# A decoder layer on eight cores: low parts of weights moved from GpSimd to VectorE, x loaded ahead of weights, the norm's root moved

## The chip, the cores and the metric

The kernel runs on all 8 cores of one Trainium2 chip. Every core runs the same program on its own 128 rows of the 1024 tokens and computes for itself what it needs of the other rows; the cores exchange nothing. The metric is the device time in microseconds (us) of the slowest core. In the texts PE is TensorE, ACT is ScalarE, DVE is VectorE, POOL is GpSimd and SP is SyncE, as in the profile.

## The reference

```
a = rms_norm(x, norm_mix_pre);  proj = a @ w_in          # queries, keys and values of all branches, gates
# 8 heads: compressed blocks of keys, 8 selected blocks of 64 keys, window of 512 keys; 8 heads: window of 128 with sinks
o_nsa = g0 * o_cmp + g1 * o_selected + g2 * o_window;  o_swa = banded_attention(...)
h = x + rms_norm(concat(o_nsa, o_swa) @ w_out, norm_mix_post)
u = square(relu(rms_norm(h, norm_mlp_pre) @ w_up))       # 1024 -> 4096
out = h + rms_norm(u @ w_down, norm_mlp_post)            # 4096 -> 1024
```

D_MODEL and SEQ are 1024, a head has 64 columns, all inputs are float32.

## The kernel before

**Split products.** A float32 product is made of three passes of PE in the type fp32r: every operand is split into a high part (`w_hi`, `x_parts`, `m_hi`, `u_hi`: a copy by ACT that rounds) and a low part (operand minus high part, by DVE or POOL), and PE adds high x high, low x high and high x low (`three`, L708 to L710; `kv_product`, L721, in the start). Weights come from HBM in pieces of 128x1024 (512 KB) into `raw` buffers, loaded by SP in the order of the list `RAW`; ACT and DVE prepare them in the order of the list `PREPARE` (start) and of a planned order (attention). A piece has a number m: 0 to 15 are columns of w_in (`Kc`, `Kw`, `Ks`, `Q1`, `Q0`, `Kl`), from `PAIR_O` on w_out, from `PAIR_MLP` on w_up and w_down. `BY_POOL` lists the pieces whose low part POOL makes (L1596): the first four of w_out and the first six of the MLP.

**Start.** PE accumulates seven results at once (`FIRST`): four products `kv` (transposed keys and values of the compressed branch, 128x512 each) and three `unit`s (rows of tokens by two 256-column blocks). Both need x transposed, times the norm's gain, in 8 chunks k. The outer loop takes k = 0 to 3 (`N_OUTER` = 4) for all seven results, and then each result takes its k = 4 to 7 by itself. The norm's factor is applied afterwards: ACT squares each chunk, DVE adds the squares (`sq_sum`), and PE sums them over partitions with a matmul by ones (L765), for one half of the tokens after result n = 1 and for the other half after n = 2, into the same bank, so that the second sum waits for ACT to have taken the root of the first (`s_std`, L1078). DVE then makes the reciprocal (`all_factors`, L1316), multiplies the first kv result (`kv_rows(0)`, L1309), makes the second reciprocal, and takes eight diagonals (L1324), which releases `s_rstd`. The eighth result of PE (`SUMS_BANK`, the unit `Kw` of tile 3) lies in the bank of the sums and waits for `s_rstd`; ACT's `z_b` and `v` wait for it too. In DVE's order the low parts of the four `Q1` pieces, of the gate's weights (`gw_lo`, L1298) and `nsink` (L1300) stand ahead of `all_factors(0)`.

**Attention.** The order of PE, ACT, DVE, POOL and SP from about 89 us to the end of w_out is written by `plan()`: a list scheduler with a cost for each operation and, for each kind, a number in `later` that is added to its possible start when the next operation is picked. PE has products by the `Kl` pieces (`piece`), scores (L910, L911), transposes of probabilities (`turn`, L932), products by v (`weigh`, L948, L949) and products by w_out (`project`; the first eight split, the last eight in plain float32, L960). DVE takes scores out of PSUM with the mask and a row minimum (`take`, L1405); ACT does exp (L1141) and the high part of each transposed tile (`pt_hi`), DVE its low part (`pt_lo`, L1469), POOL scales probabilities (L1566, L1575). Both the scores of the last block and w_out's product use PSUM banks 0 to 3: the product has banks 0 and 1, and `project` waits for `s_sc` to count all of `ITEMS`, that is, for the last `take`.

**Post-norm, MLP, end.** After w_out's product ACT squares it and takes the root, DVE makes the reciprocal (`row_rstd`) and the matrix `diag` (identity times that factor, L1502), and PE transposes x and the product at once (L984). The MLP is 16 stages of 24 matmuls of 128x512; a ring of 8 places holds high and low parts. At the end DVE writes columns 256 to 511 and 512 to 1023 of y (L1547), while ACT scales columns 0 to 255 (`junk`) and POOL adds h to them (L1605); SP stores the three pieces.

Of the kernel before, what the change touches and what calls it, by code (L numbers as in the profile page):

```python
# [19 lines left out]
ALU = mybir.AluOpType  # L20
ACT = mybir.ActivationFunctionType
AX = mybir.AxisListType

P = 128
# [36 lines left out]
BY_POOL = [*range(PAIR_O, PAIR_O + 4), *range(PAIR_MLP, PAIR_MLP + 6)]  # L61
# [10 lines left out]
RAW = ([("x", 0), ("w", 0), ("w", 1), ("w", 2), ("x", 1), ("x", 2), ("x", 3), ("w", 3), ("x", 4), ("w", 4), ("w", 5), ("x", 5), ("x", 6), ("x", 7)]  # L72
# [122 lines left out]
def layer(nc, xT, x_own, weights, w_gate, first_in, gains, w1, w2, pe_in, sinks, consts, out):  # L195
    SL = [float(s) for s in slopes()]
    ctx = ExitStack()
    with ctx:
# [167 lines left out]
        s_d, s_o, s_op, s_out = sem("down_ready"), sem("out_ready"), sem("out_ready_by_pool"), sem("out_stored")  # L366
        s_ys = sem("first_columns_scaled")
# [79 lines left out]
        def plan():  # L447
# [23 lines left out]
            def needs(what, n):  # L471
# [72 lines left out]
            def cost(what, n):  # L544
                if what == "scores":
                    return 450 if ITEMS[n][1] is None else 0.84 * width(item_b[n]) + 10
# [6 lines left out]
                if what == "scale":  # L553
                    b, j = n
                    return 1.8 * SEQ + 50 if BLOCKS[b][0] == "cmp" else (HPG if j is None else 1) * (0.833 * width(b) + 244)
                if what in ("hi", "lo", "weigh") and BLOCKS[step_b[n]][0] == "cmp":
                    return {"hi": 264, "lo": 335, "weigh": 860}[what]
                if what == "project":
                    return 680 if n < 8 else 915
                return {"gain_product": 2400, "turn_keys": 430, "keys_hi": 600, "keys_lo": 660, "piece": 1440, "a_hi": 1600, "a_lo": 540, "load": 1500, "w_hi": 1000, "w_lo": 1200, "pool_lo": 2400, "turn": 430, "weigh": 430,  # L560
# [11 lines left out]
            while left:  # L572
# [20 lines left out]
                free[e] = done[(w, n)] = start + cost(w, n)  # L593
# [14 lines left out]
        N_OUTER = 4  # L608
        STORED = [slice(0, 256), slice(256, COLS), slice(COLS, D_MODEL)]
        BEGIN = {("x", 0): COLS, ("w", 0): FIRST_W}  # L610
        PREPARE = []
        for item in RAW[:RAW_NO["x", OWN] + 1]:
            PREPARE.append(item)
            PREPARE += [("square", 0)] if item == ("w", 0) else [("square", item[1])] if item[0] == "x" and item[1] else []
        PREPARE += [("w", PAIR["Q1", p]) for p in range(4)]
# [9 lines left out]
        def _(sp):  # L625
# [69 lines left out]
            for n, cols in enumerate(STORED[1:]):  # L695
                sp.wait_ge(s_o, n + 1)
                sp.dma_start(out[:, cols], y[:, cols]).then_inc(s_out, 16)
            sp.wait_ge(s_op, 1)
            sp.dma_start(out[:, STORED[0]], y[:, STORED[0]]).then_inc(s_out, 16)
# [4 lines left out]
        def _(pe):  # L704
# [247 lines left out]
            def project(n):  # L952
# [13 lines left out]
                pe.wait_ge(s_sc, len(ITEMS))  # L966
# [66 lines left out]
        def _(act):  # L1033
# [26 lines left out]
            copy(w_hi[PLACE[0]][:, 0, 0:FIRST_W], first_w[:, 0:FIRST_W]).then_inc(s_w0h, 1)  # L1060
# [182 lines left out]
            act.wait_ge(s_yl, 1)  # L1243
            act.wait_ge(s_rn, 3)
            copy(junk[0][:, STORED[0]], y[:, STORED[0]], scale=stat[:, 2:3]).then_inc(s_ys, 1)


        @block.vector
        def _(dve):
# [30 lines left out]

            dve.wait_ge(s_x0h, 1)
# [220 lines left out]
            TS(diag[:], ident[:], stat[:, 0:1], None, ALU.mult).then_inc(s_dg, 1)  # L1502
# [43 lines left out]
            for cols in STORED[1:]:  # L1546
                STT(y[:, cols], y[:, cols], stat[:, 2:3], h[:, cols], ALU.mult, ALU.add).then_inc(s_o, 1)  # L1547
# [3 lines left out]
        def _(pool):  # L1551
# [51 lines left out]

            pool.wait_ge(s_ys, 1)
            pool.tensor_tensor(y[:, STORED[0]], junk[0][:, STORED[0]], h[:, STORED[0]], ALU.add).then_inc(s_op, 1)  # L1605

# [58 lines left out]
```

## Time and profile before

| | |
|---|---|
| median of 3 runs, device | 278.92 us (278.79 to 309.52) |
| the profiled execution, device | 278.95 us |
| its span, slowest core (core 0) | 276.8 us; the other cores 274.1 to 275.9 us |
| busy of the span, core 0 | PE 258.6, DVE 206.8, ACT 191.9, POOL 56.9 us |
| granted TensorE clock, mean of a core | 0.993 to 0.998 of full speed |

The device time of the profiled execution is 2.15 us over its span, and it lies within 0.03 us of the median. The profile has each instruction with start and duration in us from the start of the span. A matmul's duration includes the time in which it overlaps its neighbours in the pipeline, so the distance between two starts tells what one costs.

### The profile page before, as it was taken

What the parts mean: (1) busy time and instruction counts of PE and PEld (TensorE: products, weight loads), DVE (VectorE), ACT (ScalarE), POOL (GpSimd) and SP (SyncE); (2) the same over time, 40 slices, a digit from 0 to 9 for tenths busy, and PEclk for the clock granted to TensorE, in tenths of its full rate; (3) what the DMA queues carried; (4) which work ended last, traced back from release to release, by engine and by line L of the source; (5) the groups of instructions that cost most, each with busy time, mean ns of one, the idle gap of its engine ahead of it and who ended that gap; (6) DMA issues with size and microseconds to landing.
All of it is one profiled execution on the core that took longest, in us unless ns stands there. A gap on an engine that the chain in (4) does not pass through costs nothing.

```text
span 276.8 us, 4190 instructions; the slowest of 8 cores (274.1 to 276.8 us)
## 1 busy us (share of the span) xinstructions
PE 258.6 (93%) x1497; PEld 220.1 (80%) x1497; DVE 206.8 (75%) x345; ACT 191.9 (69%) x314; POOL 56.9 (21%) x49
## 2 busy tenths in 40 slices
PE   0799989999999999999989999999999999999991
PEld 0588768989998999996868885788888888888780
DVE  1799979993296777886895762498999898778852
ACT  2899671321594778737898985488999888496922
POOL 0000030000000221246799899100000000000001
PEclk9999999999999999999999999999999999999998
DMA  6999984093656620000179999419999999999802
GB/s 141 292 335 325 312 283 159 4 315 112 220 150 231 230 76 0 4 0 2 56 248 277 300 313 313 167 43 277 317 336 328 344 342 325 281 334 335 306 3 77
DMA packets 17588, 58.90 MB, mean 213 GB/s; under 512 B 2592, under 2 KB 3360, under 8 KB 17440
## 3 DMA queue, kind: packets, MB, share of 16 engines
q1 hardware_dynamic: 17424, 58.50, 65.4%
q10 hardware_dynamic: 144, 0.14, 0.3%
q8 instruction: 12, 0.20, 0.3%
q14 instruction: 8, 0.07, 0.1%
HBM read 58.11 MB, written 0.52 MB: 212 GB/s over the span
## 4 chain that ended last, share of the span: by engine, by line
PE 40%; issue 38%; DMA 8%; POOL 5%; DVE 5%; ACT 2%; SPq 1%; POOLq 0%; ACTq 0%
PE psum L708 6%; PE psum L710 6%; PE psum L709 6%; PE psum L793 5%; DMA raw<-weights 4%; DMA raw<-xT 4%; PE psum L932 4%; POOL w_lo L1596 3%; PE psum L911 3%; PE psum L910 3%; DVE sq_sum L1296 2%; PE psum L713 2%; PE psum L948 2%; PE psum L949 2%; PE psum L721 1%
## 5 line engine op out<-in xcount | busy, mean ns | idle before, releaser
L1264 DVE TENSOR_TENSOR w_lo<-raw,w_hi 128x1024 fp32r<-128x1024 f32 (+1 forms) x74 | 86.8, 1218 | 11.3 <-ACT w_hi L1034 10.6
L1034 ACT ACTIVATE w_hi<-raw 128x1024 fp32r<-128x1024 f32 (+1 forms) x84 | 85.1, 1052 | 13.5 <-DMA raw<-weights 10.9
L708 PE MATMUL psum<-w_hi,x_parts 128*128 128x256 f32 (+1 forms) x136 | 40.8, 300 | 0.5 <-DVE w_lo L1264 0.5
L710 PE MATMUL psum<-w_lo,x_parts 128*128 128x256 f32 (+1 forms) x136 | 40.1, 295 | 0.0
L709 PE MATMUL psum<-w_hi,x_parts 128*128 128x256 f32 (+1 forms) x136 | 40.1, 295 | 0.0
L721 PE MATMUL psum<-x_parts,w_hi 128*128 128x512 f32 x64 | 22.3, 441 | 8.5 <-ACT w_hi L1034 8.2
L708 PEld LDWEIGHTS psum<-w_hi,x_parts 128*128 128x128 f32 x136 | 25.9, 190 | 1.7 <-DVE w_lo L1264 0.7
L709 PEld LDWEIGHTS psum<-w_hi,x_parts 128*128 128x128 f32 x136 | 25.9, 191 | 0.8
L710 PEld LDWEIGHTS psum<-w_lo,x_parts 128*128 128x128 f32 x136 | 25.9, 191 | 0.6
L708 PE MATMUL psum<-w_hi,u_hi 128*128 128x512 f32 x64 | 25.7, 402 | 0.4 <-DVE u_lo L1523 0.4
L1469 DVE TENSOR_TENSOR pt_lo<-psum,pt_hi 128x512 fp32r<-128x512 f32 x30 | 19.8, 686 | 7.5 <-ACT pt_hi L1034 7.4
L708 PE MATMUL psum<-w_hi,m_hi 128*128 128x512 f32 x64 | 25.1, 392 | 0.0
L710 PE MATMUL psum<-w_lo,u_hi 128*128 128x512 f32 x64 | 25.0, 391 | 0.0
L709 PE MATMUL psum<-w_hi,u_lo 128*128 128x512 f32 x64 | 24.9, 390 | 0.0
L710 PE MATMUL psum<-w_lo,m_hi 128*128 128x512 f32 x64 | 24.9, 390 | 0.0
L709 PE MATMUL psum<-w_hi,m_lo 128*128 128x512 f32 x64 | 24.9, 389 | 0.0
L1596 POOL TENSOR_TENSOR w_lo<-raw,w_hi 128x1024 fp32r<-128x1024 f32 x10 | 23.8, 2405 | 3.4 <-ACT w_hi L1034 3.4
L721 PEld LDWEIGHTS psum<-x_parts,w_hi 128*128 128x128 f32 x64 | 12.6, 205 | 12.4 <-ACT w_hi L1034 8.2
L1605 POOL TENSOR_TENSOR y<-junk,h 128x256 f32<-128x256 f32 x1 | 0.8, 793 | 99.3 <-ACT junk L1034 99.3
L1034 ACT ACTIVATE pt_hi<-psum 128x512 fp32r<-128x512 f32 x30 | 17.0, 597 | 5.1 <-PE psum L932 2.9
L1575 POOL TENSOR_SCALAR p_swa<-p_swa,rgate 128x256 f32<-128x256 f32 x8 | 3.7, 481 | 59.0 <-DVE rgate L1454 59.0
L1278 DVE SCALAR_TENSOR_TENSOR x_parts<-raw,first_w,x_parts 128x1024 fp32r<-128x1024 f32 (+1 forms) x9 | 10.5, 1164 | 6.7 <-ACT x_parts L1034 6.7
(184 smaller groups left out, 539.3 us busy)
## 6 DMA issues: line engine op xcount, KB each, us to landing
raw<-weights SPq DMA_DIRECT2D x87, 512.0 KB, 10.8
raw<-xT SPq DMA_DIRECT2D x8, 512.0 KB, 14.1
raw<-w SPq DMA_DIRECT2D x8, 512.0 KB, 6.8
gain<-gains SPq DMA_DIRECT2D x1, 1024.0 KB, 7.6
t_d<-consts SPq DMA_DIRECT2D x1, 512.0 KB, 3.5
x_res<-x_own SPq DMA_DIRECT2D x1, 512.0 KB, 17.0
gain_out<-gains SPq DMA_DIRECT2D x1, 512.0 KB, 15.2
raw<-weights SPq DMA_DIRECT2D x1, 384.0 KB, 7.5
```

What stands on the lines that cost most here:

```text
L708: pe.matmul(dst, a_hi, hi, start=first, stop=False)
L709: pe.matmul(dst, a_lo, hi, start=False, stop=False)
L710: return pe.matmul(dst, a_hi, lo, start=False, stop=last)
L721: return pe.matmul(bank(n).rearrange("p (t q) -> p t q", q=P), w[PLACE[PAIR["Kc", k // 4]]][:].rearrange("p a c -> p (a c)")[:, at:at + P] ...
L793: last = pe.matmul(hidden_sums[kv][:, hh, :, late:late + CMP_PAD], raw[slot][:, at:at + P], zkv[:, 4 * (part % 2) + i, 2 * kv:2 * kv + 2, ...
L910: pe.matmul(dst, q, k_hi[:, tiles, g, :], start=True, stop=False)
L932: last = pe.transpose(bank(TURN_BANK[t])[:, j * P:(j + 1) * P], prob[kind, g][j][:, kt * P:(kt + 1) * P], ident[:])
L1034: copy = lambda dst, src, **kw: act.activation(dst, src, ACT.Copy, **kw)
L1264: TT(w_lo[PLACE[m]][:].rearrange("p a c -> p (a c)")[:, at:], raw[RAW_SLOT[RAW_NO["w", m]]][:, at:], f32(w_hi[PLACE[m]][:]).rearrange("p a ...
L1278: return STT(x[:, own, 1, i, :], tiles(raw[RAW_SLOT[RAW_NO["x", i]]][:, first:end]), gain_k[:, i:i + 1], f32(x[:, own, 0, i, :]), ALU.mult ...
L1469: TT(pt_lo[PARTS[t]][:], bank(TURN_BANK[t]), f32(pt_hi[PARTS[t]][:]), ALU.subtract).then_inc(s_lo, 1)
L1596: pool.tensor_tensor(w_lo[PLACE[m]][:].rearrange("p a c -> p (a c)"), raw[RAW_SLOT[RAW_NO["w", m]]][:], w_hi[PLACE[m]][:].rearrange("p a c ...
```

## The change

1. **Low parts.** `BY_POOL` keeps three pieces of the MLP in place of six; DVE makes the other three during attention, where it made none.
2. **Attention order.** All numbers in `later` and some costs are new, a `weigh` right behind a `turn` costs 80 ns more in the plan, and a split `project` waits for all `take`s but the last (in the plan and on the chip).
3. **Start.** x chunks 1 and 2 are loaded ahead of weight pieces 1 and 2. The high part of the first 256 weight columns is made by DVE in place of ACT. PE runs the kv products for k = 1 and 2 ahead of the units for k = 0 to 2, and the outer loop has five k. ACT's squares move back behind the weights and x that follow (`SQUARES_BEHIND`).
4. **Root.** ACT takes the root of the first half between the third and the fourth `Q1` piece, in place of after all four and the gate's weights. DVE's order is as before.
5. **Post-norm and end.** ACT makes `diag` in place of DVE. At the end DVE writes all of y, in the order 0 to 511, 512 to 767, 768 to 1023, and ACT's and POOL's part of it goes.

```diff
-BY_POOL = [*range(PAIR_O, PAIR_O + 4), *range(PAIR_MLP, PAIR_MLP + 6)]
+BY_POOL = [*range(PAIR_O, PAIR_O + 4), *range(PAIR_MLP, PAIR_MLP + 3)]
-RAW = ([("x", 0), ("w", 0), ("w", 1), ("w", 2), ("x", 1), ("x", 2), ("x", 3), ("w", 3), ...
+RAW = ([("x", 0), ("w", 0), ("x", 1), ("x", 2), ("w", 1), ("w", 2), ("x", 3), ("w", 3), ...
...
-            later = {"turn_keys": -180, "keys_hi": -838, "keys_lo": -53, "scores": -258, "weigh": -164, "hi": 115, "post": -108, "project": -130, "out_copy": -244,
-                     "exp": 431, "scale": 2424, "scale_last": -995, "gain_product": 3756, "w_hi": 399, "out_lo": -785, "a_lo": -159, "w_lo": 957, "a_hi": 328,
-                     "out_hi": 268, "turn": -179, "piece": -114, "out_mix": -299, "lo": 59, "take": -241, "pool_lo": 2887}
+            later = {"turn_keys": -321, "keys_hi": -1597, "keys_lo": -71, "scores": -396, "weigh": -309, "hi": -48, "post": -58, "project": -282, "out_copy":
+                     1685, "exp": 178, "scale": 2124, "scale_last": 1029, "gain_product": 1552, "w_hi": 132, "out_lo": -437, "a_lo": -516, "w_lo": 420, "a_hi":
+                     -210, "out_hi": -4606, "turn": -310, "piece": -234, "out_mix": -1958, "lo": 92, "take": -92, "pool_lo": 648}
...
-                    return [("take", len(ITEMS) - 1), ("out_lo", CLOSES[PROJECT[n][1] // 2]), low(PAIR_O + n // 2)]
+                    return [("take", len(ITEMS) - 2), ("out_lo", CLOSES[PROJECT[n][1] // 2]), low(PAIR_O + n // 2)]
...
-        N_OUTER = 4
-        STORED = [slice(0, 256), slice(256, COLS), slice(COLS, D_MODEL)]
+        N_OUTER = 5
+        STORED = [slice(0, COLS), slice(COLS, COLS + 256), slice(COLS + 256, D_MODEL)]
+        SQUARES_BEHIND = {("w", 1): 0, ("w", 2): 1, ("x", 3): 2, ("x", 4): 3, ("w", 5): 4, ("x", 6): 5}
...
+        PREPARE += [("square", 6), ("square", 7)] + [("w", PAIR["Q1", p]) for p in range(4)]
...
-            for k in range(N_OUTER):
-                for n in range(len(FIRST)):
-                    if k or FIRST[n][0] != "kv":
-                        last = products(n, [k])
+            every, units = range(len(FIRST)), range(4, len(FIRST))
+            for k, ns in [(1, range(4)), (2, range(4))] + [(k, units) for k in range(3)] + [(k, every) for k in range(3, N_OUTER)]:
+                for n in ns:
+                    last = products(n, [k])
...
-                pe.wait_ge(s_sc, len(ITEMS))
+                pe.wait_ge(s_sc, len(ITEMS) - 1)
...
             for what, i in PREPARE:
                 if what == "w":
                     convert(i)
+                    if i == PAIR["Q1", 2]:
+                        std_half(0)
                     continue
...
             copy(gw_hi[:], gw_raw[:]).then_inc(s_gh, 1)
-            for half in range(2):
-                act.wait_ge(s_sum, half + 1)
-                act.activation(std_all[:, half * COLS:(half + 1) * COLS], sums, ACT.Sqrt, bias=eps[:], scale=1.0 / D_MODEL).then_inc(s_std, 1)
+            std_half(1)
...
             root(0)
+            act.wait_ge(s_rn, 1)
+            copy(diag[:], ident[:], scale=stat[:, 0:1]).then_inc(s_dg, 1)
...
+            dve.wait_ge(s_w0, 16)
+            dve.tensor_copy(w_hi[PLACE[0]][:, 0, 0:FIRST_W], first_w[:, 0:FIRST_W]).then_inc(s_w0h, 1)
...
-            for cols in STORED[1:]:
+            for cols in STORED:
                 STT(y[:, cols], y[:, cols], stat[:, 2:3], h[:, cols], ALU.mult, ALU.add).then_inc(s_o, 1)
```

## Rows read from the trace of the kernel before

**Rows 1.** All cores: span and mean granted TensorE clock.

```profile
core 0: 276.8 us, clock 0.997
...
core 5: 275.9 us, clock 0.993
```

**Rows 2.** Stages of core 0: busy us (x instructions) of each engine, clock, DMA.

```profile
180.00:200.00 20.00, 20.00 (x94) 16.52 (x93) 18.52 (x21) 18.11 (x26) 0.00 (x0) 1.00 0.71 208
```

**Rows 3.** PE of core 0 in order, start stage: start, duration, instruction, idle before.

```profile
8.20 3.78 PE L721 MATMUL psum<-x_parts,w_hi 128*128 128x512 f32 x8 [8.20 <-ACT w_hi L1034]
...
13.02 0.31 PE L708 MATMUL psum<-w_hi,x_parts 128*128 128x256 f32 x1
...
18.95 0.28 PE L708 MATMUL psum<-w_hi,x_parts 128*128 128x256 f32 x1
...
21.10 0.63 PE L721 MATMUL psum<-x_parts,w_hi 128*128 128x512 f32 x2
...
23.85 0.28 PE L708 MATMUL psum<-w_hi,x_parts 128*128 128x256 f32 x1
...
37.03 1.02 PE L765 MATMUL psum<-sq_sum,ones 128*128 128x512 f32 x2
...
41.75 1.12 PE L765 MATMUL psum<-sq_sum,ones 128*128 128x512 f32 x2 [0.94 <-ACT std_all L1078]
...
54.10 0.28 PE L708 MATMUL psum<-w_hi,x_parts 128*128 128x256 f32 x1
```

**Rows 4.** ACT of core 0 in order, around the root.

```profile
37.09 1.06 ACT L1034 ACTIVATE w_hi<-raw 128x1024 fp32r<-128x1024 f32 x1 [1.17 <-DMA raw<-weights]
38.38 1.06 ACT L1034 ACTIVATE w_hi<-raw 128x1024 fp32r<-128x1024 f32 x1 [0.24 <-DMA raw<-weights]
...
39.72 1.28 ACT L1078 ACT_TABLE_LOAD   x1
41.01 0.69 ACT L1078 ACTIVATE std_all<-psum,eps 128x512 f32<-128x512 f32 x1
```

**Rows 5.** DVE of core 0 in order, from there to the row factors.

```profile
39.48 1.23 DVE L1264 TENSOR_TENSOR w_lo<-raw,w_hi 128x1024 fp32r<-128x1024 f32 x1
40.62 0.35 DVE L1298 TENSOR_TENSOR gw_lo<-gw_raw,gw_hi 128x192 fp32r<-128x192 f32 x1
40.89 0.17 DVE L1300 TENSOR_SCALAR nsink<-sink 128x8 f32<-128x8 f32 x1
41.80 3.35 DVE L1316 RECIPROCAL rstd_all<-std_all 128x512 f32<-128x512 f32 x1 [0.75 <-ACT std_all L1078]
...
52.83 2.43 DVE L1309 TENSOR_TENSOR zkv<-psum,rstd_all 64x256 f32<-64x256 f32 x4
```

**Rows 6.** Core 5: its last matmul, and a stage after it.

```profile
269.74 0.39 PE L710 MATMUL psum<-w_lo,u_hi 128*128 128x512 f32 x1
...
272.00:273.00 1.00, 0.00 (x0) 0.00 (x0) 0.83 (x2) 0.51 (x1) 0.38 (x1) 0.56 0.03 9
```

**Rows 7.** POOL's low parts in the page: busy, mean ns | idle before.

```profile
L1596 POOL TENSOR_TENSOR w_lo<-raw,w_hi 128x1024 fp32r<-128x1024 f32 x10 | 23.8, 2405 | 3.4 <-ACT w_hi L1034 3.4
```

**Rows 8.** POOL and DVE of core 0 at work together.

```profile
121.05 1.91 POOL L1570 TENSOR_TENSOR wmask<-t_d,selmask 128x1024 f32<-128x1024 f32 x1 [6.00 <-DVE probc L1450]
...
122.02 0.96 DVE L1456 TENSOR_TENSOR rgate<-rgate,gate 128x4 f32<-128x4 f32 x1
```

**Rows 9.** PE and then DVE of core 0, around the last scores.

```profile
143.30 0.39 PE L911 MATMUL psum<-k_lo,qa 128*128 128x512 f32 x1
145.06 0.47 PE L708 MATMUL psum<-w_hi,qa 128*128 128x512 f32 x1 [1.37 <-issue]
...
142.35 1.23 DVE L1405 CUSTOM_DVE_ANT_0 p_sel<-psum,wmask 128x1024 f32<-128x1024 f32 x1 [0.29 <-PE psum L911]
```

**Rows 10.** The end of core 0: SP's last store.

```profile
274.33 0.34 SPq L699 DMA_DIRECT2D out<-y  x1
```

**Rows 11.** DVE of core 0 at the end.

```profile
272.58 1.15 DVE L1547 SCALAR_TENSOR_TENSOR y<-y,stat,h 128x256 f32<-128x256 f32 x2
```

More of the change, by code:

```diff
@@ L545, in cost @@
                 if what == "scores":
-                    return 450 if ITEMS[n][1] is None else 0.84 * width(item_b[n]) + 10
+                    return 450 if ITEMS[n][1] is None else {2: 240, 5: 640, 8: 935}[width(item_b[n]) // P]
                 if what == "take":
@@ L554, in cost @@
                     b, j = n
-                    return 1.8 * SEQ + 50 if BLOCKS[b][0] == "cmp" else (HPG if j is None else 1) * (0.833 * width(b) + 244)
+                    return 1.8 * SEQ + 50 if BLOCKS[b][0] == "cmp" else (HPG if j is None else 1) * (0.98 * width(b) + 190)
                 if what in ("hi", "lo", "weigh") and BLOCKS[step_b[n]][0] == "cmp":
@@ L558, in cost @@
                 if what == "project":
-                    return 680 if n < 8 else 915
-                return {"gain_product": 2400, "turn_keys": 430, "keys_hi": 600, "keys_lo": 660, "piece": 1440, "a_hi": 1600, "a_lo": 540, "load": 1500, "w_hi": 1000, "w_lo": 1200, "pool_lo": 2400, "turn": 430, "weigh": 430,
+                    return 690 if n < 8 else 860
+                return {"gain_product": 2400, "turn_keys": 430, "keys_hi": 600, "keys_lo": 660, "piece": 1440, "a_hi": 1600, "a_lo": 540, "load": 1500, "w_hi": 1000, "w_lo": 1200, "pool_lo": 2400, "turn": 437, "weigh": 460,
                         "hi": 490, "lo": 605, "out_copy": 760, "out_mix": 870, "out_hi": 410, "out_lo": 740}[what]
@@ L592, in plan @@
                 _, e, w, n, start = best
-                free[e] = done[(w, n)] = start + cost(w, n)
+                free[e] = done[(w, n)] = start + cost(w, n) + (80 if w == "weigh" and order["PE"][-1][0] == "turn" else 0)
                 if e == "DVE" and shared(w, n):
@@ L603, in layer @@
         ORDER["ACT"].insert(ORDER["ACT"].index(("hi", len(STEPS) - 1)) + 1, ("root_table", 0))
-        N_OUTER = 4
-        STORED = [slice(0, 256), slice(256, COLS), slice(COLS, D_MODEL)]
+        N_OUTER = 5
+        STORED = [slice(0, COLS), slice(COLS, COLS + 256), slice(COLS + 256, D_MODEL)]
         BEGIN = {("x", 0): COLS, ("w", 0): FIRST_W}
         PREPARE = []
+        SQUARES_BEHIND = {("w", 1): 0, ("w", 2): 1, ("x", 3): 2, ("x", 4): 3, ("w", 5): 4, ("x", 6): 5}
         for item in RAW[:RAW_NO["x", OWN] + 1]:
             PREPARE.append(item)
-            PREPARE += [("square", 0)] if item == ("w", 0) else [("square", item[1])] if item[0] == "x" and item[1] else []
-        PREPARE += [("w", PAIR["Q1", p]) for p in range(4)]
+            if item in SQUARES_BEHIND:
+                PREPARE.append(("square", SQUARES_BEHIND[item]))
+        PREPARE += [("square", 6), ("square", 7)] + [("w", PAIR["Q1", p]) for p in range(4)]
         GELU_BEFORE = fill_no("key", (8, 9))
@@ L694, in _ @@
             sp.dma_start(gain_out[:], gains[:, 2, :]).then_inc(s_last_gain, 16)
-            for n, cols in enumerate(STORED[1:]):
+            for n, cols in enumerate(STORED):
                 sp.wait_ge(s_o, n + 1)
                 sp.dma_start(out[:, cols], y[:, cols]).then_inc(s_out, 16)
-            sp.wait_ge(s_op, 1)
-            sp.dma_start(out[:, STORED[0]], y[:, STORED[0]]).then_inc(s_out, 16)
             sp.wait_ge(s_out, 16 * len(STORED))
@@ L1059, in _, with std_half @@
             copy(x[:, 0:4, 0, 0, :], tiles(raw[0][:, 0:BEGIN["x", 0]]), scale=gain_k[:, 0:1]).then_inc(s_x0h, 1)
-            copy(w_hi[PLACE[0]][:, 0, 0:FIRST_W], first_w[:, 0:FIRST_W]).then_inc(s_w0h, 1)
+            def std_half(half):
+                act.wait_ge(s_sum, half + 1)
+                act.activation(std_all[:, half * COLS:(half + 1) * COLS], sums, ACT.Sqrt, bias=eps[:], scale=1.0 / D_MODEL).then_inc(s_std, 1)
             for what, i in PREPARE:
@@ L1242, in _ @@
             root(2)
-            act.wait_ge(s_yl, 1)
-            act.wait_ge(s_rn, 3)
-            copy(junk[0][:, STORED[0]], y[:, STORED[0]], scale=stat[:, 2:3]).then_inc(s_ys, 1)
         @block.vector
@@ L1501, in _ @@
             row_rstd(0)
-            TS(diag[:], ident[:], stat[:, 0:1], None, ALU.mult).then_inc(s_dg, 1)
             for q in range(2):
@@ L1600, in _ @@
                 {"scale": scale, "out_lo": mixed_lo, "pool_lo": convert, "gain_product": gain_product}[what](n)
-            pool.wait_ge(s_ys, 1)
-            pool.tensor_tensor(y[:, STORED[0]], junk[0][:, STORED[0]], h[:, STORED[0]], ALU.add).then_inc(s_op, 1)
 def kernel(**inputs):
```

5 lines of the change are left out of this document (2 added, 3 removed).

## The prediction

> **What bounds the kernel now.** Read the list of cores first: core 0 ends last at 276.8 us, core 5 next at 275.9 [rows 1]. All cores show the full clock, so nothing is lost to throttling over the whole span. Then the page's busy times: PE 258.6 of 276.8 us. What PE does not use decides, so I read PE's instructions in order of time and looked for gaps. In the MLP there is nearly none: between 180 and 200 us PE is busy for all 20 [rows 2]. The gaps are in the start (8.20 us before the first matmul, then slow or waiting until the unit at 18.95, and a wait ahead of the second sum at 41.75 [rows 3]), one of 1.37 us at 145.06 in attention [rows 9], and the end after the last matmul. The chain of waits of this kernel is of little use for the middle: it is followed back from POOL's last add, and from 174 us to the end it shows one step of 99 us called issue, which is POOL waiting for the end. POOL's low parts stand on that chain and still hold nobody up that I could find.
>
> **The start, step by step.** Costs of PE: the 18 matmuls of the three units for one k take 18.95 to 21.10, 2.15 us; the 12 of the four kv products for one k take 21.10 to 23.85, 2.75 us [rows 3]. The first 12 of the kernel take 8.20 to 13.02, 4.82 us, because they run at half the pace (eight in 3.78 us) [rows 3]. In the changed kernel DVE makes the first w_hi beside ACT's x_hi, ACT's copy of it (0.3 us of ACT's time between starts) is gone, and PE starts at about 7.9 and ends the first group at 12.7. x 1 now lands where w 1 did, so its parts are ready at about 12.3, and x 2 follows ahead of its turn at 15.5. From there I find no wait: two kv groups (5.50), three unit groups (6.45), k = 3 and 4 for all (9.80), and k = 5 to 7 for n = 0 and 1 (6 x 2.75 / 4 = 4.13), together 25.9. The first sum starts at 12.7 + 25.9 = 38.6. In the kernel before it starts at 37.03 [rows 3], earlier, since with four outer k it had 3.6 us less in front of it. After it come two sums, 0.88 us each (37.03 to the end of n = 2 at 40.66 is 3.63, less 2.75), 4.13 of kv and 6.45 of units: PE is through with all seven results at 50.9, against 54.10 now [rows 3]. That looks like a gain of 3.2 us.
>
> **What is late next: the root.** The eighth result waits for `s_rstd`. Before, DVE's reciprocal starts at 41.80 and the next work after `s_rstd` at 52.83 [rows 5]: 11.0 us of fixed work (two reciprocals, one kv_rows, eight diagonals), with 1.3 us of slack to PE's 54.10. After the change ACT comes to `std_half(0)` at 38.15, when the third Q1 piece is copied [rows 4]. The table load of 1.28 us can run there. But the sum is not ready: started at 38.6, it takes 1.02 us to its result [rows 3], 39.6. Root 0.69 [rows 4]: 40.3. Only now ACT copies the fourth Q1 piece (it landed by 38.38 [rows 4]), 1.06: 41.35. DVE's order is unchanged, so the reciprocal stands behind that piece's low part, gw_lo and nsink, which take from 39.48 to 41.06, 1.58 us [rows 5]. The reciprocal starts at about 43.0, 1.2 us later than now, and `s_rstd` comes at 54.0 to 54.1. PE, ready at 50.9, waits 3.1 us and starts the eighth result at about 54.1: where it starts today. **The start gives 0 us on core 0.** Bounds: a gain of 1.3 us if the reciprocal could start at 41.80 as now, and a loss of 0.7 us, which is what the same arithmetic gives on a core that has its reciprocal earlier now (core 1). ACT, DVE and SP work behind `s_rstd` comes 1.2 us later; the tightest user is the first `hidden`, at 63 us, which needs kv_rows(3), now done at 60.4, so 1.4 us of cover are left. Squares and x lows in the new order end by 35.3 us, 3 us ahead of the sum; they cost nothing, and would cost one for one once 3 us later.
>
> **Attention.** PE's work is the same. `project` no longer waits for the last take: PE ends the scores at about 143.5, waits for the take that ends at 144.96, and starts at 145.06 [rows 9]. The seventh take ends at 142.35 + 1.23 = 143.58 [rows 9], so PE can start at 143.7: **1.35 us** gained, if what follows is not late. The scaled probabilities of the selected block are done at 148.7 and used at 150.6, 1.9 us of cover; the gain products end at 171.9 and are used at 174.8, 2.9 us. ACT is the engine to watch, over 90% busy from 140 to 160 us, but it has 2.9 us of idle from 140 to 170, more than 1.35. So I take 1.35, with bounds from 2.5 (all idle of PE from 89 to 175 us, and some of the 80 ns at each switch) to a loss of 1.5 (see the rivals). The new numbers in `later` change little within PE: its kinds move by about the same 140. They put POOL's lows ahead of its scaling and DVE's takes less far ahead of its lows.
>
> **Low parts.** Three of POOL's, 2405 ns each [rows 7], go, 7.2 us; DVE gets three of 1.23 us [rows 5], 3.7 us. POOL's last low ended at 174.2, and its piece is not read before 185 us, so the removal by itself gives 0. DVE is about half idle from 150 to 170 us, so the addition costs 0 if it is put into gaps. The row that speaks against it: a tiny DVE instruction with both inputs in SBUF, started at 122.02, took 0.96 us and ended at 122.98, just as POOL's, started at 121.05, did [rows 8]; the same instruction takes 0.17 elsewhere. So a DVE low part can stand still until POOL is through. The Trainium skill says the same ("SBUF — State Buffer", section "Who interferes with whom"): a VectorE instruction with two SBUF inputs contends with a GpSimd instruction that reads SBUF, and whoever comes second waits for the whole of the other. That rule, with which this trace agrees, speaks against this change; the forecast without it would be the same, as its price is carried by a rival below.
>
> **Post-norm and end.** `diag` on ACT takes about the 0.29 us it took on DVE, right after the same reciprocal: 0. At the end DVE writes 512 and 256 columns in 1.15 us from 272.58 [rows 11]; a third piece of 256 adds 0.4, so the last is ready at 274.1 in place of 274.3, and the last store starts at 274.05 in place of 274.33 [rows 10]: **0.3 us** gained, bounds 0 and 0.5. In the MLP PE bounds; on core 0 DMA is late by 0.6 us near its end against cores 1, 2, 3, 5 and 6, which may come or go: bounds plus and minus 0.6.
>
> **Sum.** 276.8 - 0 - 1.35 - 0 - 0.3 = 275.15 of span; 2.15 around it give 277.3. The profiled execution (278.95) stands for the median (278.92).
>
> **Rivals.**
> 1. **The clock falls while PE waits for the root.** After its last matmul, which ended at 270.13, core 5 has a mean clock of 0.56 in the stage 272 to 273 [rows 6]: half speed, 1.2 GHz, from about 272.1, after 2.0 us of idling. On the other cores it fell 2.6 to 4.7 us after. A wait of 3.1 us lies between: in two cores of eight it would have been enough. The price is what the slow first group shows, 4.82 for 2.75, 2.1 us on the core that is hit; as most hit cores are not the slowest, 1.5 us of the time: 278.8. Against it: today no wait of PE after 14 us is over 1.4 us, so no row shows it in mid-kernel. The Trainium skill has this rule ("TensorE: Matmul & The Clock Gate", section "HAM oscillation"): an idle gap that is long enough puts the engine back to half rate, and the cost is paid at every such gap; the fall at the end of the trace agrees.
> 2. **The root is not late.** If sum and root come as early as now, PE gains the 1.3 us of slack: 276.0. Against it is DVE's unchanged order.
> 3. **Attention gives nothing.** ACT or the turned tiles' buffers take the place of the wait at 145.06, since ACT has exps until 146.4 and the next pt_hi at 147.16: 278.65.
> 4. **Slower: DVE's low parts hold up pt_lo.** Each of the three waits up to 2.4 us for POOL and takes 1.2, 3.6 in all; four buffers of turned tiles at 0.9 us a step cover some 2.7 us of it. That leaves 0.9 us each, 2.7 in all: 277.3 + 2.7 = 280.0. From 1.6 us of waiting on, two of the three lows, the kernel is slower than now; it takes that they are placed while POOL works on its own lows or the gain products, with pt_lo behind them. For it: POOL is busy from 154.8 to 162 and 164.8 to 174 us. Against: the plan knows of the sharing, and DVE has gaps of 2 us there.
>
> **How the numbers follow.** Forecast 0.40 (277.3, own range 276.3 to 278.2), rival 1 0.20, rival 2 0.10, rival 3 0.15, rival 4 0.15. The range 275.6 to 280.0 takes in all of them, but for the far ends. 2%, about what a measurement of this kernel can tell from no change, is 5.6 us: faster means under 273.3, which needs the whole 3.2 us of the start and 2.4 more, and slower over 284.5, which needs twice rival 4. I give each 0.02.
>
> **What would show it.** Right: PE idle about 3 us ahead of its eighth result, near 54 us on core 0; DVE's first reciprocal at about 43, behind the fourth Q1 low part; the first sum at 38.6; no gap at 145; the last store 0.3 us sooner after the last matmul. Wrong: a PE that goes from the seventh to the eighth result with no wait; matmuls of the eighth result 0.24 us apart in place of 0.12 (rival 1); DVE low parts of over 2 us between 150 and 175 with a waiting PE behind them (rival 4).

## The result, and the profile after

The changed kernel takes 284.71 us (median of 282.69, 284.44, 284.98 and 300.33) against 279.28 us for the kernel before on the same chip. The ratio is 1.018, 95% interval 1.0138 to 1.0222: **slower by 1.8%** (whether by 2% the interval leaves open). The forecast was 277.3, its range 275.6 to 280.0; the result lies above it. (The 300.33, like the 309.52 of before, is an execution in which one die ran disturbed; every ratio here and below leaves such executions out, while the medians take them in.)

The list of cores comes first again. The profiled execution took 284.44 us. Where [rows 1] had 276.8 at the top, all cores but one are now above 279, and their mean clock fell from 0.993 and more to 0.982 to 0.992:

```profile
core 0: 276.2 us, clock 0.992
core 1: 280.1 us, clock 0.985
core 2: 282.5 us, clock 0.982
...
core 6: 279.4 us, clock 0.983
```

A mean over 280 us hides a short fall; so read the granted clock by stages. First PE of core 2 in order around its eighth result (start, duration, instruction, idle before), where [rows 3] had 54.10 with no wait:

```profile
50.86 0.28 PE L709 MATMUL psum<-w_lo,x_parts 128*128 128x256 f32 x1
54.10 0.55 PE L707 MATMUL psum<-w_hi,x_parts 128*128 128x256 f32 x1 [2.96 <-DVE rstd L1328]
54.45 0.42 PE L708 MATMUL psum<-w_hi,x_parts 128*128 128x256 f32 x1
54.66 0.42 PE L709 MATMUL psum<-w_lo,x_parts 128*128 128x256 f32 x1
...
57.31 0.28 PE L707 MATMUL psum<-w_hi,x_parts 128*128 128x256 f32 x1
57.43 0.28 PE L708 MATMUL psum<-w_hi,x_parts 128*128 128x256 f32 x1
```

And stages of core 2 (length of the stage, then busy us of PE, PE's loads, DVE, ACT, POOL, then the granted clock, DMA share, GB/s), then the stage 59 to 60 of core 1:

```profile
50.00:51.00 1.00, 1.00 (x10) 0.93 (x8) 1.00 (x1) 0.00 (x0) 0.00 (x0) 1.00 0.00 0
53.00:54.00 1.00, 0.00 (x0) 0.00 (x0) 0.97 (x11) 0.01 (x1) 0.00 (x0) 0.86 0.00 0
56.00:57.00 1.00, 1.00 (x6) 1.00 (x6) 0.93 (x3) 1.00 (x4) 0.00 (x0) 0.50 1.02 393
58.00:59.00 1.00, 1.00 (x8) 0.91 (x7) 0.99 (x2) 0.42 (x2) 0.00 (x0) 1.00 1.00 160
```

```profile
59.00:60.00 1.00, 1.00 (x5) 0.86 (x5) 0.99 (x2) 0.58 (x2) 0.00 (x0) 0.55 0.89 258
```

The matmuls start 0.21 us apart, in place of 0.12, as long as the clock is at its lower level, 1.2 GHz: for 3.0 us of PE's work on core 2, for 6.0 on core 1 (53.92 to 59.89). That happened on all eight cores.

The root's chain is the one that the forecast named: the root waits for the sum, and the reciprocal stands behind the fourth low part, `gw_lo` and `nsink`. ACT and then DVE of core 2, against [rows 4] and [rows 5]:

```profile
35.63 1.28 ACT L1062 ACT_TABLE_LOAD   x1
39.67 0.69 ACT L1062 ACTIVATE std_all<-psum,eps 128x512 f32<-128x512 f32 x1 [2.76 <-PE psum L764]
40.26 1.05 ACT L1033 ACTIVATE w_hi<-raw 128x1024 fp32r<-128x1024 f32 x1
```

```profile
41.34 1.23 DVE L1266 TENSOR_TENSOR w_lo<-raw,w_hi 128x1024 fp32r<-128x1024 f32 x1 [3.79 <-ACT w_hi L1033]
42.48 0.35 DVE L1302 TENSOR_TENSOR gw_lo<-gw_raw,gw_hi 128x192 fp32r<-128x192 f32 x1
42.75 0.17 DVE L1304 TENSOR_SCALAR nsink<-sink 128x8 f32<-128x8 f32 x1
42.95 3.35 DVE L1320 RECIPROCAL rstd_all<-std_all 128x512 f32<-128x512 f32 x1
```

The second loss stands ahead of the last eight fp32 projects (L959), which read the last `mixed_sel`. In the kernel before, DVE of core 0 has nothing ahead of it but a wait for ACT, and PE goes through all 16 matmuls at once:

```profile
169.65 0.87 DVE L1478 TENSOR_TENSOR mixed_sel<-psum,mixed 64x256 f32<-64x256 f32 x2 [1.93 <-ACT mixed L1034]
```

```profile
168.66 7.03 PE L960 MATMUL psum<-raw,mixed_sel 128*128 128x512 f32 x16
```

In the changed kernel, DVE, POOL and PE of core 2:

```profile
169.27 6.40 DVE L1266 TENSOR_TENSOR w_lo<-raw,w_hi 128x1024 fp32r<-128x1024 f32 x2
175.70 0.87 DVE L1482 TENSOR_TENSOR mixed_sel<-psum,mixed 64x256 f32<-64x256 f32 x2
```

```profile
168.92 2.38 POOL L1592 TENSOR_TENSOR xg<-x_res,gain 128x1024 f32<-128x1024 f32 x1 [5.69 <-DMA x_res<-x_own]
171.27 3.32 POOL L1594 TENSOR_TENSOR gg<-gain 128x1024 f32<-128x1024 f32 x1
```

```profile
170.33 2.74 PE L959 MATMUL psum<-raw,mixed_sel 128*128 128x512 f32 x6
176.71 5.31 PE L959 MATMUL psum<-raw,mixed_sel 128*128 128x512 f32 x8 [3.64 <-DVE mixed_sel L1482]
```

Two low parts took 6.40 us on DVE because POOL was in `xg` and `gg`, and the `mixed_sel` that PE needs stands behind them in DVE's order. Core 0, where the load of `x_res` came a little later against the rest, shows the same two low parts in 2.35 us, done before POOL began, and no wait:

```profile
168.61 2.35 DVE L1266 TENSOR_TENSOR w_lo<-raw,w_hi 128x1024 fp32r<-128x1024 f32 x2
171.00 0.87 DVE L1482 TENSOR_TENSOR mixed_sel<-psum,mixed 64x256 f32<-64x256 f32 x2
```

```profile
169.77 3.40 POOL L1592 TENSOR_TENSOR xg<-x_res,gain 128x1024 f32<-128x1024 f32 x1 [7.20 <-DMA x_res<-x_own]
```

On core 2 the clock fell again in that wait of 3.64 us (stage 179 to 180: 0.50), and the eight projects took 5.31 us; the same eight take 3.67 on core 1, whose wait was 1.73 us.

**Stage by stage, mean of the eight cores** (us, from the starts in the traces; "Q0" is the last of PE's transposes of `z_q`, the queries, "xg" the post-norm's first matmul, "squares" ACT's last `junk`):

```
                         before    after   difference
first reciprocal starts   40.68    42.63     +1.95
to the end of rstd        10.98    10.99     +0.01
rstd to Q0                36.31    37.18     +0.87
Q0 to xg                  86.51    88.20     +1.69
xg to last squares        95.54    95.49     -0.05
to the end                 5.33     5.22     -0.11
span                     275.35   279.71     +4.36
```

The +0.87 is two things. On the two cores whose clock held in a later run of this kernel (e10), rstd to Q0 is 35.13 and 35.14 us, 1.2 less than before, since PE starts its eighth result at once, not 1.3 us later; the clock took back 2.0. The +1.69 is -0.6 for attention (85.90 on core 0, which had no wait) and +2.3 for the wait.

The metric is the slowest core, and there the second loss weighs more. Core 2 ends 5.7 us after core 0 of before: 1.4 us of that are there at Q0 (90.42 against 89.02), 4.9 come between Q0 and xg (91.44 against 86.50), and 0.6 are won behind it.

### The profile page after: what moved, and what is told of

Read it like the earlier page. It is cut to its first block, busy times and chain, and to the rows that moved or that the text cites. A ratio compares the mean times of both kernels' runs of the same rounds, so it can differ in the third digit from the quotient of the medians.

```text
span 282.5 us, 4189 instructions; the slowest of 8 cores (276.2 to 282.5 us)
## 1 busy us (share of the span) xinstructions
PE 261.7 (93%) x1497; PEld 222.4 (79%) x1497; DVE 215.5 (76%) x349; ACT 190.1 (67%) x313; POOL 50.7 (18%) x45
## 4 chain that ended last, share of the span: by engine, by line
PE 82%; DVE 13%; DMA 2%; ACT 1%; issue 1%; DVEq 0%; ACTq 0%
PE psum L707 16%; PE psum L709 16%; PE psum L708 16%; PE psum L720 7%; PE psum L792 5%; PE psum L931 4%; DVE w_lo L1266 3%; PE psum L909 3%; PE psum L910 2%; DVE rstd_all L1320 2%; DMA first_w<-first_in 2%; PE psum L959 2%; PE psum L947 2%; PE psum L948 2%; PE psum L712 2%; DVE pt_lo L1473 2%
## 5 line engine op out<-in xcount | busy, mean ns | idle before, releaser
L1266 DVE TENSOR_TENSOR w_lo<-raw,w_hi 128x1024 fp32r<-128x1024 f32 (+1 forms) x77 | 94.3, 1269 | 12.7 <-ACT w_hi L1033 12.4
L707 PE MATMUL psum<-w_hi,x_parts 128*128 128x256 f32 (+1 forms) x136 | 41.6, 306 | 3.0 <-DVE rstd L1328 3.0
L708 PE MATMUL psum<-w_hi,x_parts 128*128 128x256 f32 (+1 forms) x136 | 40.7, 299 | 0.0
L709 PE MATMUL psum<-w_lo,x_parts 128*128 128x256 f32 (+1 forms) x136 | 40.7, 299 | 0.0
L707 PEld LDWEIGHTS psum<-w_hi,x_parts 128*128 128x128 f32 x136 | 26.6, 195 | 3.9 <-issue 3.1
L708 PEld LDWEIGHTS psum<-w_hi,x_parts 128*128 128x128 f32 x136 | 26.6, 196 | 0.8
L709 PEld LDWEIGHTS psum<-w_lo,x_parts 128*128 128x128 f32 x136 | 26.5, 195 | 0.6
L1599 POOL TENSOR_TENSOR w_lo<-raw,w_hi 128x1024 fp32r<-128x1024 f32 x7 | 16.7, 2406 | 3.8 <-ACT w_hi L1033 3.8
L792 PE MATMUL psum<-zkv,raw 128*128 128x128 f32 x128 | 14.6, 274 | 0.0
L792 PEld LDWEIGHTS psum<-zkv,raw 128*128 128x128 f32 x128 | 14.5, 192 | 0.0
```

The source lines that it names most:

```text
L707: pe.matmul(dst, a_hi, hi, start=first, stop=False)
L708: pe.matmul(dst, a_lo, hi, start=False, stop=False)
L709: return pe.matmul(dst, a_hi, lo, start=False, stop=last)
L792: last = pe.matmul(hidden_sums[kv][:, hh, :, late:late + CMP_PAD], raw[slot][:, at:at + P], zkv[:, 4 * (part % 2) + i, 2 * kv:2 * kv + 2, ...
L1266: TT(w_lo[PLACE[m]][:].rearrange("p a c -> p (a c)")[:, at:], raw[RAW_SLOT[RAW_NO["w", m]]][:, at:], f32(w_hi[PLACE[m]][:]).rearrange("p a ...
L1599: pool.tensor_tensor(w_lo[PLACE[m]][:].rearrange("p a c -> p (a c)"), raw[RAW_SLOT[RAW_NO["w", m]]][:], w_hi[PLACE[m]][:].rearrange("p a c ...
```

## The experiments

Ratios are to the kernel before, run on the same chip as each (medians there 280.5 to 281.1 us). An expectation in us goes by the first measurement, in which the kernel before took 279.28 us: divide it by that to compare.

**e1: the start put back.** All of the diff's start is undone, the rest stays.

> The changed kernel with its start put back to that of the kernel before (loads, squares, products' order, first weights' high part, both square roots at the end of ScalarE's preparation); attention, the low parts and the end as changed. Theory 1 (the wait of PE for rstd, in which the clock falls on every core, costs some 3 us, and DVE's two low parts ahead of the last mixed sum cost the other 2 to 3): 281 to 282 us, eighth result of 24 products again 2.9 us long, no granted clock under 0.9 between 50 and 60 us, the wait ahead of the last eight projects (1.7 to 3.6 us) still there. Rival A (the start costs only the lateness of the reciprocal, 1.2 us at most; the attention order costs the rest): 283.5 us. Rival B (all of it is the start): 278 us or less.

Measured: 282.63 us, ratio 1.0063 (1.0035 to 1.0091). Clock 1.00 on all cores from 50 to 60; the wait for `mixed_sel`, 1.73 us, on three cores. Attention, low parts and end cost 0.6% without the new start, so rival B falls; the 1.2% between this and the changed kernel's 1.018 is more than the 0.4% that rival A leaves to the start.

**e2: the reciprocal ahead.** `put_off()` is `convert(PAIR["Q1", 3])` and the four lines taken out above it.

```
                 if what == "w":
-                    convert(i)
+                    if i != PAIR["Q1", 3]:
+                        convert(i)
...
-            dve.wait_ge(s_gh, 1)
-            TT(gw_lo[:], gw_raw[:], f32(gw_hi[:]), ALU.subtract).then_inc(s_gl, 1)
-            dve.wait_ge(s_const, 16 * 8)
-            link(TS(nsink[:], sink[:], -1.0, None, ALU.mult))
...
             last.then_inc(s_rstd, 1)
+            put_off()
             kv_rows(1)
```

> The changed kernel, with VectorE's fourth Q1 low part, gate low part and sink shift moved behind the increment of rstd, so that the first reciprocal starts right after the first square root, at 40.4 in place of 43.0. Theory 1: s_rstd comes at 51.5, PE waits under 1 us, the clock stays at full speed, the eighth result ends at 54.4 in place of 58.4 on core 2; 281 us. Rival A (the clock's fall is made good by what waits behind it: ScalarE and VectorE bound the products after it): the wait is shorter but under 1 us is gained, 283.7 us. Rival C (the clock falls in a short wait too, since the products ahead of it are done early anyway): the granted clock still falls and only the 2.6 us of lateness go, 282 us.

Measured: 279.11 us, **ratio 0.9951** (0.9913 to 0.9988). DVE of core 2 now waits for ACT's root alone:

```profile
41.56 3.35 DVE L1324 RECIPROCAL rstd_all<-std_all 128x512 f32<-128x512 f32 x1 [0.78 <-ACT std_all L1062]
```

On the mean core the reciprocal starts at 40.71. PE waits 1.46 us on core 2, under 0.6 on the others, no clock falls, and Q0 comes at 86.96 in place of 90.80. The gain was above every theory's number. I had reckoned it on core 2, where Q0 comes 2.6 us sooner, and the mean core gains 3.8. And part of the ratio is not this edit's: in this execution the wait for `mixed_sel` was 1.73 us on three cores, where the first one of the changed kernel had up to 3.64 on seven (Q0 to xg 86.67 in place of 88.20). Rivals A and C fall: the clock holds, and the gain is more than the lateness.

**e3: another wait for the eighth result.** The bank it writes is last read by the second root, and the wait is put on that:

```
                 if n == SUMS_BANK:
-                    pe.wait_ge(s_rstd, 1)
+                    pe.wait_ge(s_std, 2)
```

> The changed kernel, with one wait altered: TensorE's eighth first result waits for the second square root (the last reader of its bank) in place of rstd. Theory 1: the eighth result starts at 51.0 right behind the others, ends at 54, and the clock stays up; the next unit follows at once, since bank 0 is taken by then; rstd still comes at 54.1. Gain 3 to 5 us at the end of that unit, of which VectorE, which takes the banks only from 54.1 on, keeps back some: 280.5 us. Rival A (VectorE's and ScalarE's taking of the first banks is the bound from 54 us on): 283.7 us.

Measured: 281.39 us, ratio 1.000 (0.9969 to 1.0031). The eighth result follows at once and the clock stays at 1.00; the wait moved to the first `hidden`, behind DVE's zkv rows, 1.57 us on core 2:

```profile
60.26 0.36 PE L784 MATMUL psum<-zeros 128*128 128x264 f32 x1 [1.57 <-DVE zkv L1313]
```

rstd to Q0 is 33.8 us on every core, but the reciprocal is as late as in the changed kernel (42.88), and the wait for `mixed_sel` was there on four cores, up to 2.77 us. Rival A falls. Not waiting and waiting less are two different mends: here 3.4 us per core came from work put in the gap and a clock that held.

**e4: the low parts last.** DVE makes two of its low parts behind the last `mixed_sel`.

```
         ORDER = plan()
+        late = [("w_lo", PAIR_MLP + i) for i in (4, 5)]
+        ORDER["DVE"] = [o for o in ORDER["DVE"] if o not in late]
+        at = ORDER["DVE"].index(("out_mix", CLOSES[-1])) + 1
+        ORDER["DVE"][at:at] = late
```

> The changed kernel, with VectorE's low parts of the fifth and sixth MLP weights moved behind the last mixed sum in its order. Theory 1: the last mixed sum comes at 172 in place of 176, the wait ahead of the last eight projects falls under 0.5 us on every core, the slowest core (2) gains 3.5 us and the others 1.7, so the time falls by 1.7 to 2.5, to 282.5 us. Rival A (the mixed sum is late because ScalarE's copy of the last weighed rows is late, not because of the low parts): the wait stays, 284.7 us. Rival D (the low parts' lateness then holds up the loads or the first MLP products): the wait moves behind the post-norm, 284.7 us, with a new idle time of PE on the first up products.

Measured: 282.23 us, ratio 1.0064 (1.0038 to 1.009). The wait is gone on all eight cores, and Q0 to xg is 86.00 us; the clock still falls at the eighth result on six. The low parts still meet POOL's `gg` (3.37 us for one), but nobody stands behind them: rivals A and D fall.

**e5: the clock alone.** Ahead of the wait for rstd, PE computes the eighth result once for nothing. Nothing is earlier by it; only the gap is filled.

```
                 if n == SUMS_BANK:
+                    pe.wait_ge(s_std, 2)
+                    for k in range(KD):
+                        three(bank(n % 8)[:, 0:256], ...)
                     pe.wait_ge(s_rstd, 1)
```

> The changed kernel, with the eighth first result computed twice: a first time, for nothing, as soon as the second square root has read the bank (24 more matmuls, 2.9 us, which fill TensorE's wait for rstd), and again after rstd. Everything else, rstd's own time too, stays. It prices the fall of the clock by itself. Theory 1: no core shows a granted clock under 0.95 between 50 and 60 us; from the end of rstd to the last turn of Q0 35.2 to 35.4 us on every core, as on the two cores whose clock held in the run with the low parts last, in place of 36.6 to 37.8: 1.3 to 2.6 us less per core; ratio to the kernel before 1.009 to 1.013 in place of 1.018. Rival A (the work after the wait is bound by VectorE, so a slow TensorE costs nothing): no gain, 1.018. Rival E (the extra matmuls delay the real ones): 1.02 or more.

Measured: 281.48 us, ratio 1.0019 (0.9984 to 1.0055). rstd is as late as in the changed kernel (first reciprocal 42.56 on the mean core), and **24 useless matmuls make the kernel faster**. Core 2, from the useless result to the real one:

```profile
52.38 0.28 PE L709 MATMUL psum<-w_lo,x_parts 128*128 128x256 f32 x1
52.65 0.39 PE L707 MATMUL psum<-w_hi,x_parts 128*128 128x256 f32 x1
```

```profile
53.00:54.00 1.00, 1.00 (x11) 1.00 (x10) 0.97 (x3) 1.00 (x5) 0.00 (x0) 1.00 0.40 102
```

rstd to Q0: 35.07 to 35.08 us on every core, against 36.5 to 37.8. So the fall costs 1.4 to 2.7 us a core, and rivals A and E fall. The ratio improved by more than that: in this execution the wait for `mixed_sel` was there on three cores and not on seven (Q0 to xg 86.65 in place of 88.20).

**e6: attention put back.** GpSimd's six low parts, the old `later`, costs and projects' wait; start and end as changed.

> The changed kernel with its attention part put back to that of the kernel before (GpSimd makes six low parts of the MLP's first weights, the attention order and its costs, and the first projects' wait for the last scores as before); start and end as changed. Theory 1 (the clock falls in the wait for rstd and costs 1.3 to 2.6 us per core besides a reciprocal that is 1 to 2 us later; attention by itself costs 0.6%): no wait for the last mixed sum on any core, granted clock down between 50 and 60 us on most cores, ratio to the kernel before 1.008 to 1.014. Rival H (the start's cost shows only together with the attention order, in the low parts that meet the gain products): 1.004 or less.

Measured: 283.53 us, ratio 1.0038 (0.9992 to 1.0085). Theory 1's ratio was too high, and the ratio is where rival H had it. What the trace shows is theory 1's, as the start's cost is there with the old attention order: reciprocal at 42.81, clock down on six of eight cores, rstd to Q0 35.14 us on the two whose clock held and up to 37.90 on the rest, no wait for `mixed_sel`, and the gap of 1.37 us back at 146.

**e7 and e12: both mends, e2 and e4.**

> The changed kernel with both mends: VectorE's fourth Q1 low part, gate low part and sink shift behind the increment of rstd, and the low parts of the fifth and sixth MLP weights behind the last mixed sum. Theory 1: the first by itself gave a ratio of 0.995 with the wait ahead of the last eight projects still on three cores (1.7 us); without it the slowest core is about 1.3 us sooner: 0.989 to 0.992. Rival F (the weights' loads bound the MLP from here on: the time from the post-norm's first product to the last square grows as the post-norm starts sooner, seen as 97.3 in place of 95.4 us on the slowest core): 0.995 still.

Measured: 277.99 us, **ratio 0.9891** (0.9843 to 0.994), from four executions: this one beats both kernels.

> The changed kernel with both mends (root's reciprocal ahead, low parts last), the same kernel as in the run of that name, beside the run above on one chip. Theory 1: the changed start is worth 1.1 us once its wait is short (35.27 us from rstd to the last turn of Q0 in place of 36.23), so it stands 0.3 to 0.6% below the run above: 0.988 to 0.994. Rival (the start's reordering has no worth of its own, the first result was of the chip): within 0.2% of the run above.

Measured: 278.65 us, ratio 0.9946 (0.9915 to 0.9976), beside e11 (below) at 1.0011. The profiled time of the first was 278.06 us, with core 5 as its last:

```profile
core 4: 271.9 us, clock 0.995
core 5: 276.2 us, clock 0.994
```

xg to the last squares is 96.8 and 96.5 us. On the first one's chip it is 95.9 in e5 and e9, on the second one's 96.5 in e11 too: what rival F takes back is between nothing and 0.9 us, and these runs do not settle it. It is seen on core 5 as PE waiting at 258.8 for DVE, which had waited for ACT, whose copy at 255.24 had waited 0.90 us for a load of weights:

```profile
258.80 0.50 PE L711 MATMUL psum<-w_hi,u_hi 128*128 128x512 f32 x1 [1.38 <-DVE u_lo L1535]
```

**e8: all three mends.**

> As the run before, and TensorE's eighth first result waits for the second square root in place of rstd; VectorE's fourth Q1 low part stands behind the first two results' rows, the gate low part and the sink shift behind all four. Theory 1: first reciprocal at 40.7 on the mean of the cores in place of 42.9; the first hidden product starts 9.2 us after rstd (8 us and one low part), so the last turn of Q0 comes at 85.5 in place of 86.9 on the mean core: 0.985 to 0.989. Rival F (the weights' loads bound the MLP): 0.992 to 0.995, with TensorE waiting over 1 us for low parts at 255 to 262.

Measured: 278.45 us, ratio 0.9892 (0.985 to 0.9934), from four executions: as e7. rstd to Q0 is 35.07 us, 0.2 less than e7. My 85.5 for Q0 was a slip of addition: 33.8 (e3) and one low part of 1.2 give 35.0, and Q0 at 86.7; it came at 86.44.

**e9: `x_res` sooner.** DVE's order is untouched.

```
-            for n in range(RAW_GROW, RAW_GROW + MANY - FEW):
+            for n in range(RAW_GROW, RAW_GROW + 2):
                 load(n)
             sp.wait_ge(s_tr, STEP_END[NO["win", 1]])
             sp.dma_start(x_res[:], x_own).then_inc(s_late, 16)
+            for n in range(RAW_GROW + 2, RAW_GROW + MANY - FEW):
+                load(n)
```

> The changed kernel with only the load of the own rows of x moved ahead of five of the seven MLP loads before it, so that GpSimd's two gain products run earlier; VectorE's order with its two low parts ahead of the last mixed sum stays. Theory 1 (those low parts take 3.1 to 3.4 us each only beside a GpSimd product, and 1.22 alone): the products are over by 169, both low parts take 1.22 us, and the wait ahead of the last eight projects is gone on every core; ratio near that of the run with the low parts last, 1.006 to 1.010. Rival G (the low parts in that place cost the wait by themselves): waits as in the changed kernel, 1.018.

Measured: 281.96 us, ratio 1.0038 (1.0006 to 1.0071). POOL's `gg` is through at 168.87 and DVE's same two low parts, at the same place, take 1.2 us each on core 2; rival G falls. The clock still falls on six cores:

```profile
163.12 2.41 POOL L1594 TENSOR_TENSOR xg<-x_res,gain 128x1024 f32<-128x1024 f32 x1
165.49 3.38 POOL L1596 TENSOR_TENSOR gg<-gain 128x1024 f32<-128x1024 f32 x1
```

```profile
169.34 2.35 DVE L1268 TENSOR_TENSOR w_lo<-raw,w_hi 128x1024 fp32r<-128x1024 f32 x2
```

Two cores kept a wait of 0.32 and 0.08 us.

**e10: the changed kernel again.**

> The changed kernel itself, unaltered, on the chip on which the run above is made. Theory 1: ratio 1.014 to 1.022 as measured first; the clock falls in TensorE's wait for rstd on most cores, and the wait for the last mixed sum is there on each core on which GpSimd's first gain product starts less than 2.3 us after the first project that reads the selected rows, and on no other. Rival (the first measurement was of an unlucky chip): 1.00 to 1.01.

Measured: 285.25 us, ratio 1.0123 (1.0038 to 1.0207). The clock fell on six of eight cores. This chip is that of e1 to e4 and e6. The interval reaches down to the ratios of e1, e4 and e6, so what a single mend is worth rests on the stages of the traces more than on the ratios. The wait for `mixed_sel` was there on cores 0, 1, 2 and 5, where `xg` started -0.26, 1.88, 1.68 and 1.18 us after the first fp32 project; not on 3, 4, 6 and 7, with 2.55, 2.37, 2.99 and 2.93. The same holds on all 48 cores with this order of DVE and of the late loads (the changed kernel twice, e1, e2, e3, e5): a wait up to 2.22 us always, from 2.32 on never. So the wait is a race with one DMA, and that is one reason why one ratio of this kernel differs from the next.

**e11: start put back, low parts last.**

> The changed kernel with its start put back to that of the kernel before and the low parts of the fifth and sixth MLP weights behind the last mixed sum: the attention part and the end by themselves, mended. Theory 1: from the last turn of Q0 to the post-norm's first product 85.9 us on every core in place of 86.5, no wait for the last mixed sum: ratio 0.996 to 0.999, the attention part being worth 0.6 us. Rival F (the MLP gives some of it back in waits for weights): 0.999 to 1.004.

Measured: 280.80 us, ratio 1.0011 (0.9973 to 1.005). Q0 to xg is 86.01 us, no core waits: attention's 0.5 us is there, and the ratio does not show it. It lies in rival F's range, above theory 1's. The changed start, once mended, is worth the distance from here to e12, 0.65% (give or take some 0.5): the reciprocal 1.2 us sooner and 0.95 less from rstd to Q0.

## Why the prediction was wrong, point by point

Two steps failed: "PE, ready at 50.9, waits 3.1 us and starts the eighth result at about 54.1: where it starts today", which priced the wait without the clock behind it, and "the addition costs 0 if it is put into gaps" for DVE's low parts.

- **The start's working: right in its steps, not in what came after them.** The forecast was made on core 0 of before, and core 2's numbers match it: first sum at 38.61 (forecast 38.6), PE through at 50.86 + 0.28 (50.9), root at 39.67 (39.6), reciprocal at 42.95 (43.0), a wait of 2.96 us (3.1), the eighth result at 54.10 (54.1). That they match to 0.1 us is in part luck: on core 0 itself all of it came some 0.8 us sooner (first sum 37.86, reciprocal 42.19, eighth result 53.33), and over the cores the reciprocal starts between 41.20 and 43.58. The wait is 2.95 or 2.96 us on every core. "The start gives 0 us on core 0" failed in what came after: the step took the eighth result's own time as unchanged. It grew by 1.4 us on core 2, and was made at half clock, in part or whole, on every core.
- **Rival 1: the price right, the chance wrong.** 2.1 us on a core that is hit; e5 gives 1.4 to 2.7. But it was put at 0.20, on "in two cores of eight it would have been enough", worked out from how long after the last matmul the clock had fallen in one trace [rows 6]. It was enough in eight of eight, and in 32 of 40 cores over the five executions with that wait (the changed kernel twice, e4, e6, e9). A wait of 3 us that the change itself makes was already in the working; it should have carried its clock in the forecast. The Trainium skill ("TensorE: Matmul & The Clock Gate", section "HAM oscillation") says that each long enough idle gap sends the engine back to half rate and that the cost recurs with each; the trace agrees, twice on core 2.
- **The lateness of the reciprocal was judged on core 0.** 1.2 us was forecast, and 0.4 came there (42.19 against 41.80); on the mean core it is 1.95, as core 0 had been the latest of before (41.80 against 39.95 on core 1). The bound of 0.7 us of loss named this, at 0.7; with the start's own gain of 1.2 us it came to 0.8 us on the mean core, and to 1.6 on core 1, from which the bound was worked out.
- **Attention: 1.35 forecast, 0.6 measured.** The gap at 145 is gone, and PE's idle time between Q0 and xg falls from 1.71 to 0.69 us on core 0, new waits of 0.37 us included; but PE's busy time grows from 84.79 to 85.21, likely as its instructions are in another order, which no run tests by itself. "PE's work is the same" was true of the instructions and not of the time.
- **"Low parts 0" failed: the largest miss, beside the clock.** The mechanism was rival 4's, a DVE low part that stands still until POOL is through, at 0.15. I looked for `pt_lo` behind it; what stood behind it was the last `mixed_sel`, without which PE had nothing to do. And I took POOL as at its own lows or gain products at fixed times, where the gain products follow a load, `x_res`, that lands just then. In the kernel before, SP issues that load 60.6 to 62.0 us after Q0, in the changed one 62.6 to 64.2, so that `xg`, which started 1.5 us ahead of the first fp32 project, now starts up to 2.3 us behind it. e4 and e9 each remove the wait, one by DVE's order, one by POOL's time. The Trainium skill ("SBUF — State Buffer", section "Who interferes with whom") has the rule of the shared port; 1.22 us alone and 3.37 beside POOL is its size here.
- **Post-norm and end.** `diag` on ACT was put at 0: on core 0 PE's first matmul with it starts 1.99 us after the first with `xg`, in place of 1.88, so 0.1. The end: 0.3 forecast; the last store starts 3.20 us after the last matmul, in place of 3.31, so 0.1.
- **Sum.** Forecast -1.65 us, on core 0, where it is -0.65 (276.18): the start +0.8, which is the clock's 1.5 less a gain of 0.7, attention -0.6, the MLP -0.5, the end -0.3. The slowest core is another now, and the mean core is +4.36: start +0.8, clock +2.0, attention -0.6, wait +2.3, end -0.2. Of the 6 us between forecast and mean core, the clock and the wait for `mixed_sel` are 4.3. (A slip besides: "slower over 284.5, which needs twice rival 4" does not add up, as 277.3 and 5.4 are 282.7.)

What stays open: why the clock held in eight of 40 waits of the same length (one of them 3.26 us long), and what makes the load of `x_res` land earlier on one core than on another; moved ahead of five others (e9), it is issued 60.5 us after Q0 on every core.

## What to carry to other kernels

When a reordering makes the matrix engine early and its input late, price the wait twice: its length, and the slow matmuls after it. Either bring the last engine of the chain forward (e2) or give the matrix engine work for the gap; even useless work pays (e5). And before an SBUF-to-SBUF operation is moved from GpSimd to VectorE, look at what stands behind it on VectorE at the moment when a DMA lets GpSimd start: put it behind the result that the matrix engine waits for, not ahead of it (e4).

## What the runs showed of the hardware

- Over the fourteen profiled executions, PE has 57 waits of 1.36 to 2.78 us after 44 us: the clock held through every one. Of 35 waits of 2.94 to 3.00 us it fell to half in 28, of the six from 3.23 to 4.01 us in five. Then it stayed there for 2.8 to 6.2 us of PE's work. On three cores the fall came only 1.1 to 1.3 us after PE had started again (core 5 of e6 and of e9, core 7 of e10).
- A DVE TENSOR_TENSOR with both inputs in SBUF (128x1024, 1.22 us) takes 3.37 us if it starts just behind a POOL one (2.35 us), and POOL's next takes 3.32 to 3.40 in place of 2.35: the two take turns by whole instructions.
- Twenty-four extra matmuls in a gap brought an eight-core kernel from 1.018 and 1.012 of the kernel before, in other measurements, to 1.002; part of that is the chance of the `mixed_sel` wait.
